# Nine transposes of residual tiles in a two-layer hybrid decoder, moved from TensorE to VectorE's 32x32 squares

## The chip, the cores and the metric

The kernel runs on one core of one Trainium2 chip. The metric is the device time of one execution in microseconds (us), given as the median of several runs.

## What is computed

Two decoder layers on x of 256 tokens by 2048 features, in float32. Each layer adds a token mixer and then a gated feed-forward product to the residual x. The mixer is gated linear attention (GLA) in layer 0 and forgetting attention (FoX) in layer 1. Cut to what matters here:

```
for i in range(DEPTH):                       # DEPTH = 2
    h = rms_norm(x, norm_mix[i])
    x = x + mixer_i(h)                       # ends in ... @ w_o   (2048 x 2048)
    h = rms_norm(x, norm_ffn[i])
    x = x + (silu(h @ w_gate) * (h @ w_up)) @ w_down   # 2048 x 5632, 5632 x 2048
```

`rms_norm` divides by the root mean square over the 2048 features and multiplies by a gain.

## The kernel before

**Products.** Each big product has its 256 tokens as two blocks of 128 rows and is computed in output tiles of 512 columns (`N`). The product's left side is kept transposed, features on partitions: `xt` for a residual, `yt` for a mixer's output, `ht` for the hidden values. To keep float32 precision each operand is split in a high half (rounded to fp32r) and the rest, and three matmuls are made for each piece: high x high, high x low, low x high (lines 336 to 338). The scaling of rows by the norm is applied at the output; the gains are applied when x is transposed.

**Chunks.** Weights stream in chunks of 256 rows by 512 columns (0.5 MB) through four slots. SyncE loads a chunk into `raw` once the low half that was made from the slot's previous chunk is done (line 254). ScalarE rounds it to `w_hi` (`hi`, line 554) once TensorE has used that slot's previous chunk, VectorE subtracts to get `w_lo` (`lo`, line 894), and TensorE makes 12 matmuls with it. A tile has 8 chunks where the inner dimension is 2048 (`CH`) and 22 in the down products (`HCH`, inner dimension 5632). Each engine runs its own written-out order, and semaphores are its only ties to the others. The routine `tile` of each engine goes through a tile's chunks j = 0, 1, 2, ..., and other work is hung on fixed places of it.

**Output products** (`out_and_ffn`, for GLA at about 344 to 435 us and for FoX later). They have four tiles t. When TensorE has finished tile t, VectorE adds the residual (`add_x`, line 927, hung behind low half 2 of the following tile), which gives the new x in `stage`. GpSimd copies it back to `xres`, and ScalarE sums its squares for the norm (`squares`, behind high half 2). Then it has to be transposed for the next product:

- TensorE, at chunk 4 of the following tile, makes eight 128x128 transposes into `tp` in PSUM (`turn`, line 306).
- ScalarE, behind high half 6, writes `xt_hi` = rounded gain x `tp` in four instructions (`turn_x`, line 598).
- VectorE, behind low half 6, writes `xt_lo` = gain x `tp` − `xt_hi` in four instructions (`turn_x`, line 935).
- TensorE waits for both at its chunk 6.

**Hidden tiles.** The feed-forward tiles of `ht` are transposed without TensorE: `swap_h` (line 951) makes 16 VectorE transposes, each for one pair of 32-row and 32-column positions of the four 128x128 pieces of both token blocks, from `stage` to `hraw` (named `ht_raw` in rows). In the first down tile they are hung four each behind low halves 3 to 6. ScalarE and VectorE then read `hraw` (`turn_h`, lines 605 and 960).

**Down products.** Tiles t = 1 to 3 of the first down product carry `add_x` and a TensorE turn of the residual tile t − 1, as the output products do. The last residual tile of each of the three products is turned in the first tile of the next product. The second down product only adds and stores.

## Time and profile before

| | |
|---|---|
| median of 3 runs | 2366.73 us (2366.46 to 2367.95) |
| span of the profiled execution | 2364.5 us |
| TensorE busy | 2343.2 us (99%) |
| VectorE busy | 1405.2 us (59%) |
| ScalarE busy | 1071.0 us (45%) |
| GpSimd busy | 158.8 us (7%) |
| read from HBM | 432 MB, 184 GB/s over the span |

The span runs from the first to the last instruction of the profiled execution; the runs' time is 2.2 us longer. A busy share is an average over the whole span. Which engine sets the time of a stretch is read from the waits of that stretch and from the windows cut out of it. Matmuls overlap in the rows, so a row's duration (0.39 us) is longer than the pace at which they start.

### The profile page before, as it was taken

The numbers are of one execution on the slowest core, as the hardware profiler recorded it, in microseconds if no ns is written. First come the engines' busy times: TensorE is split into PE (matmuls) and PEld (weight loads), VectorE is DVE, ScalarE is ACT, GpSimd is POOL, SyncE is SP. The second block draws the span as 40 slices with busy tenths as digits, with TensorE's granted clock in tenths as the row PEclk, the third lists the DMA queues.
The fourth block names the chain that finished last, engine by engine and source line by source line (L and its number), as shares of the span: only waits on it lengthen the run. The fifth ranks groups of instructions, "written<-read, shape, count | busy, mean of one in ns | idle before, by whom it ended". The sixth has DMA issues, their size and how long they took to land.

```text
span 2364.5 us, 30185 instructions
## 1 busy us (share of the span) xinstructions
PE 2343.2 (99%) x10706; PEld 1946.4 (82%) x10706; DVE 1405.2 (59%) x1562; ACT 1071.0 (45%) x1242; POOL 158.8 (7%) x188
## 2 busy tenths in 40 slices
PE   8999999999999999999999999999999999999999
PEld 6788878888888888888888888888888888888887
DVE  4668555566666676444465555555666666665443
ACT  5444554544444444444444456445444444444332
POOL 2224210000000000000011110001000000000000
PEclk9999999999999999999999999999999999999999
DMA  6455456566666665555667665655666666656664
GB/s 205 137 169 161 142 156 192 187 194 195 190 193 191 197 191 192 192 190 189 181 181 194 173 211 152 169 175 184 193 194 192 193 192 193 192 192 203 203 199 137
DMA packets 228196, 435.57 MB, mean 184 GB/s; under 512 B 17444, under 2 KB 17544, under 8 KB 227992
## 3 DMA queue, kind: packets, MB, share of 16 engines
q1 hardware_dynamic: 223040, 429.97, 58.9%
q0 software_dynamic: 752, 4.21, 0.5%
q8 instruction: 49, 0.80, 0.1%
q10 hardware_dynamic: 4328, 0.37, 0.1%
q14 instruction: 27, 0.22, 0.0%
HBM read 432.38 MB, written 2.11 MB: 184 GB/s over the span
## 4 chain that ended last, share of the span: by engine, by line
PE 98%; DVE 1%; ACT 0%; DMA 0%; issue 0%; POOL 0%; DVEq 0%; ACTq 0%
PE acc L336 31%; PE acc L338 31%; PE acc L337 31%; PE tp L306 1%; PE wk L438 1%; DVE w_lo L894 1%; PE wk L490 0%; PE tp L500 0%; DMA xres<-in_x_dram 0%; PE wk L412 0%; PE wk L349 0%; PE wk L350 0%; PE wk L348 0%; PE wk L516 0%; PE wk L517 0%; PE wk L518 0%
## 5 line engine op out<-in xcount | busy, mean ns | idle before, releaser
L894 DVE TENSOR_TENSOR w_lo<-raw,w_hi 128x1024 fp32r<-128x1024 f32 x816 | 1026.8, 1268 | 756.9 <-ACT w_hi L554 756.7
L554 ACT ACTIVATE w_hi<-raw 128x1024 fp32r<-128x1024 f32 x816 | 861.2, 1060 | 1033.6 <-PE acc L338 992.8
L336 PE MATMUL acc<-w_hi,xt_hi 128*128 128x512 f32 x2304 | 904.8, 393 | 5.5 <-DVE w_lo L894 3.9
L338 PE MATMUL acc<-w_hi,xt_lo 128*128 128x512 f32 x2304 | 898.6, 390 | 0.0
L337 PE MATMUL acc<-w_lo,xt_hi 128*128 128x512 f32 x2304 | 898.2, 390 | 0.0
L336 PEld LDWEIGHTS acc<-w_hi,xt_hi 128*128 128x128 f32 x2304 | 433.3, 188 | 97.9 <-DVE w_lo L894 5.0
L338 PEld LDWEIGHTS acc<-w_hi,xt_lo 128*128 128x128 f32 x2304 | 433.1, 188 | 90.4
L337 PEld LDWEIGHTS acc<-w_lo,xt_hi 128*128 128x128 f32 x2304 | 433.4, 188 | 89.5 <-issue 1.0
L336 PE MATMUL acc<-w_hi,ht_hi 128*128 128x512 f32 x704 | 274.4, 390 | 0.0
L338 PE MATMUL acc<-w_hi,ht_lo 128*128 128x512 f32 x704 | 274.1, 389 | 0.0
L337 PE MATMUL acc<-w_lo,ht_hi 128*128 128x512 f32 x704 | 274.1, 389 | 0.0
L951 DVE STREAM_TRANSPOSE ht_raw<-stage 32x256 f32<-32x256 f32 x352 | 153.4, 436 | 7.1
L336 PEld LDWEIGHTS acc<-w_hi,ht_hi 128*128 128x128 f32 x704 | 132.2, 188 | 27.4
L337 PEld LDWEIGHTS acc<-w_lo,ht_hi 128*128 128x128 f32 x704 | 132.2, 188 | 27.3
L338 PEld LDWEIGHTS acc<-w_hi,ht_lo 128*128 128x128 f32 x704 | 132.2, 188 | 27.3
L336 PE MATMUL acc<-w_hi,yt_hi 128*128 128x512 f32 x256 | 100.5, 393 | 0.0
L338 PE MATMUL acc<-w_hi,yt_lo 128*128 128x512 f32 x256 | 99.8, 390 | 0.0
L337 PE MATMUL acc<-w_lo,yt_hi 128*128 128x512 f32 x256 | 99.7, 389 | 0.0
L1337 POOL COPY xres<-stage 128x1024 f32<-128x1024 f32 x12 | 12.5, 1042 | 1056.0 <-DVE stage L927 1056.0
L338 PEld LDWEIGHTS acc<-w_hi,yt_lo 128*128 128x128 f32 x256 | 48.0, 188 | 10.1
L337 PEld LDWEIGHTS acc<-w_lo,yt_hi 128*128 128x128 f32 x256 | 48.1, 188 | 9.7
L336 PEld LDWEIGHTS acc<-w_hi,yt_hi 128*128 128x128 f32 x256 | 48.1, 188 | 9.6
(174 smaller groups left out, 906.0 us busy)
## 6 DMA issues: line engine op xcount, KB each, us to landing
raw<-in_ffn_w_gate_dram SPq DMA_DIRECT2D x176, 512.0 KB, 4.4
raw<-in_ffn_w_up_dram SPq DMA_DIRECT2D x176, 512.0 KB, 4.3
raw<-in_ffn_w_down_dram SPq DMA_DIRECT2D x176, 512.0 KB, 4.3
raw<-in_fox_w_in_dram SPq DMA_DIRECT2D x128, 512.0 KB, 5.1
raw<-in_gla_w_in_dram SPq DMA_DIRECT2D x96, 512.0 KB, 4.1
raw<-in_gla_w_o_dram SPq DMA_DIRECT2D x32, 512.0 KB, 4.4
raw<-in_fox_w_o_dram SPq DMA_DIRECT2D x32, 512.0 KB, 4.2
xres<-in_x_dram SPq DMA_DIRECT2D x4, 512.0 KB, 7.8
```

What stands on the lines that cost most here:

```text
L306: last = pe.transpose(tp[:, kk, b * P:(b + 1) * P], src[:, b, kk * P:(kk + 1) * P], ident[:, :])
L336: pe.matmul(o, xh, wh, start=(k == 0), stop=False)
L337: pe.matmul(o, xh, wl, start=False, stop=False)
L338: last = pe.matmul(o, xl, wh, start=False, stop=(k == chunks * KC_CHUNK - 1))
L438: last = pe.matmul(wk[:, b, h * P:(h + 1) * P], ks, qs, start=(kf == 0), stop=(kf == FPH - 1))
L554: nc.scalar.activation(w_hi[:, slot, :], raw[:, slot, :], ACT.Copy).then_inc(hi_done, 1)
L894: nc.vector.tensor_tensor(w_lo[:, slot, :], raw[:, slot, :], w_hi[:, slot, :].bitcast(F32), ALU.subtract).then_inc(lo_done, 1)
L951: last = nc.vector.transpose(dst[32 * j:32 * j + 32, :, :, 32 * i:32 * i + 32], src[32 * i:32 * i + 32, :, :, 32 * j:32 * j + 32])
L1337: nc.gpsimd.tensor_copy(xres[:, :, t * N:(t + 1) * N], stage[:, :, :]).then_inc(x_saved, 1)
```

## The change

Tiles 0 to 2 of the residual after each output product, and the same tiles after the first down product, are no longer transposed by TensorE. VectorE makes 16 squares of 32x32 for each, hung four each behind low halves 3 to 6 of the following tile (`four_swaps`, which `down_swaps` is renamed to). `turn_x` of ScalarE and VectorE then reads `hraw` instead of `tp`, and moves from behind half 6 to behind half 7 of the tile, so that on VectorE it stands right ahead of low half 0 of the tile after. The last residual tile of each product is still turned by TensorE. Those are nine turns: three each in the GLA output product, the first down product and the FoX output product. TensorE's output product is written out over its four tiles instead of two rounds of a loop of two.

```diff
@@ TensorE
-                with pe.Fori(0, DT // 2) as i:
-                    for t in range(2):
-                        tile(t, Lin(c_o, 2 * CH, i), t * CH, yt_hi, yt_lo, turn_n=Lin(g_o - 1 + t, 2, i))
+                for t in range(DT):
+                    tile(t % 2, Lin(c_o), t * CH, yt_hi, yt_lo, turn_n=Lin(g_o - 1) if t == 0 else None)
...
                 for t in range(DT):
                     tile(t % 2, Lin(c_down), t * HCH, ht_hi, ht_lo, HCH,
-                         turn_n=Lin(g_down - 1 + t) if t and g_down is not None else None,
                          ready=g_up + FT if t == 0 else None)
@@ ScalarE
                 hi(c, off + 7)
+                if swapped_tile is not None:
+                    swapped_tile()
...
-                    last = nc.scalar.activation(xt_hi[:, k, :], tp[:, kk, :], ACT.Copy,
+                    last = nc.scalar.activation(xt_hi[:, k, :], src[:, kk, :], ACT.Copy,
...
-                         first_turn if t == 0 else lambda: turn_x(g_o + t - 1, gain, t - 1))
+                         first_turn if t == 0 else None,
+                         swapped_tile=(lambda: turn_x(g_o + t - 1, gain, t - 1, hraw)) if t else None)
@@ VectorE
+                if swapped_tile is not None:
+                    swapped_tile()
...
-                        out=xt_lo[:, k, :], in0=tp[:, kk, :], scalar=gcol[:, gain + k:gain + k + 1],
+                        out=xt_lo[:, k, :], in0=src[:, kk, :], scalar=gcol[:, gain + k:gain + k + 1],
...
-                for t in range(DT):
-                    tile(Lin(c_o), t * CH, first if t == 0 else lambda: add_o(t - 1),
-                         first_turn if t == 0 else lambda: turn_x(g_o + t - 1, gain, t - 1))
+                def four_swaps(n):
+                    return lambda j: swap_h(n, 4 * (j - 3), 4) if 3 <= j < 7 else None
+
+                tile(Lin(c_o), 0, first, first_turn)
+                for t in range(1, DT):
+                    tile(Lin(c_o), t * CH, lambda: add_o(t - 1), swaps=four_swaps(Lin(g_o + t - 1)),
+                         swapped_tile=lambda: turn_x(g_o + t - 1, gain, t - 1, hraw))
...
-                             lambda: turn_x(g_down + t - 1, GAIN_MIX1, t - 1), chunks=HCH)
+                             chunks=HCH, swaps=four_swaps(Lin(g_down + t - 1)),
+                             swapped_tile=lambda: turn_x(g_down + t - 1, GAIN_MIX1, t - 1, hraw))
```

VectorE's order in the second tile of the GLA output product, before. `stage` is the new residual tile, `tp` the PSUM tile that TensorE transposes into:

```order
L927 TENSOR_TENSOR stage<-acc,xres 128x1024
L894 TENSOR_TENSOR w_lo<-raw,w_hi 128x1024 x4
L935 SCALAR_TENSOR_TENSOR xt_lo<-tp,gcol,xt_hi 128x256 x4
L894 TENSOR_TENSOR w_lo<-raw,w_hi 128x1024 x4
L927 TENSOR_TENSOR stage<-acc,xres 128x1024
```

The same place after the change, with the lines of the changed kernel:

```order
L932 TENSOR_TENSOR stage<-acc,xres 128x1024
L896 TENSOR_TENSOR w_lo<-raw,w_hi 128x1024
L956 STREAM_TRANSPOSE ht_raw<-stage 32x2x4x32 x4
L896 TENSOR_TENSOR w_lo<-raw,w_hi 128x1024
L956 STREAM_TRANSPOSE ht_raw<-stage 32x2x4x32 x4
L896 TENSOR_TENSOR w_lo<-raw,w_hi 128x1024
L956 STREAM_TRANSPOSE ht_raw<-stage 32x2x4x32 x4
L896 TENSOR_TENSOR w_lo<-raw,w_hi 128x1024
L956 STREAM_TRANSPOSE ht_raw<-stage 32x2x4x32 x4
L896 TENSOR_TENSOR w_lo<-raw,w_hi 128x1024
L940 SCALAR_TENSOR_TENSOR xt_lo<-ht_raw,gcol,xt_hi 128x256 x4
L896 TENSOR_TENSOR w_lo<-raw,w_hi 128x1024 x3
```

Sixteen transposes now stand between the low halves 3 to 7, and the four `xt_lo` have moved behind low half 7.

ScalarE's order in the same tile, before:

```order
L590 ACTIVATE act,sumsq<-stage 128x512 x2
L554 ACTIVATE w_hi<-raw 128x1024 x4
L598 ACTIVATE xt_hi<-tp,gcol 128x256 x4
L554 ACTIVATE w_hi<-raw 128x1024 x4
L590 ACTIVATE act,sumsq<-stage 128x512 x2
```

And after:

```order
L590 ACTIVATE act,sumsq<-stage 128x512 x2
L552 ACTIVATE w_hi<-raw 128x1024 x5
L598 ACTIVATE xt_hi<-ht_raw,gcol 128x256 x4
L552 ACTIVATE w_hi<-raw 128x1024 x3
L590 ACTIVATE act,sumsq<-stage 128x512 x2
```

The four `xt_hi` have moved behind one more high half, and read `ht_raw`.

TensorE's order at chunk 4 of the same tile, before; `yt` is the transposed output of the mixer, `REGISTER_ALU` counts for the loop:

```order
L338 MATMUL acc<-w_hi,yt_lo_53 128x512
L73 REGISTER_ALU
L306 MATMUL tp<-ident,stage 128x128 x8
L73 REGISTER_ALU
L336 MATMUL acc<-w_hi,yt_hi_52 128x512
```

And after:

```order
L336 MATMUL acc<-w_hi,yt_hi_52 128x512
L337 MATMUL acc<-w_lo,yt_hi_52 128x512
L338 MATMUL acc<-w_hi,yt_lo_53 128x512
L336 MATMUL acc<-w_hi,yt_hi_52 128x512
L337 MATMUL acc<-w_lo,yt_hi_52 128x512
```

Nothing is left there but the matmuls, and the register instructions of the loop are gone with it.

## Rows read from the trace of the kernel before

**Rows 1.** The page: the span, the engines, and TensorE's granted clock in 40 slices.
```profile
span 2364.5 us, 30185 instructions
...
PE 2343.2 (99%) x10706; PEld 1946.4 (82%) x10706; DVE 1405.2 (59%) x1562; ACT 1071.0 (45%) x1242; POOL 158.8 (7%) x188
...
PEclk9999999999999999999999999999999999999999
```
**Rows 2.** Chain by engine; TensorE's waits, 0 to 121 us (us, times, longest).
```profile
PE 98%; DVE 1%; ACT 0%; DMA 0%; issue 0%; POOL 0%; DVEq 0%; ACTq 0%
...
PE acc L336 <- DVE w_lo L894: 3.9, 3, 2.5
```
**Rows 3.** Windows: from:to length, busy us of each engine, PEclk, DMA share, GB/s.
```profile
366.97:389.65 22.68, 22.68 (x105) 18.85 (x104) 12.41 (x13) 11.05 (x16) 1.04 (x1) 1.00 0.61 194
389.65:412.31 22.66, 22.66 (x106) 18.85 (x104) 12.42 (x13) 11.05 (x16) 1.04 (x1) 1.00 0.57 181
...
914.61:936.37 21.76, 21.76 (x98) 18.02 (x96) 19.09 (x27) 9.44 (x9) 0.00 (x0) 1.00 0.60 194
```
**Rows 4.** Timeline about a turn (start us, us, instruction, [idle before <- releaser]).
```profile
377.62 0.40 PE L338 MATMUL acc<-w_hi,yt_lo 128*128 128x512 f32 x1
377.85 1.04 PE L306 MATMUL tp<-ident,stage 128*128 128x128 f32 x8
378.65 0.47 PE L336 MATMUL acc<-w_hi,yt_hi 128*128 128x512 f32 x1
```
**Rows 5.** Timeline of VectorE and ScalarE in one tile of the GLA output product.
```profile
367.17 1.22 DVE L927 TENSOR_TENSOR stage<-acc,xres 128x1024 f32<-128x1024 f32 x1 [0.34 <-PE acc L338]
...
370.75 2.36 DVE L894 TENSOR_TENSOR w_lo<-raw,w_hi 128x1024 fp32r<-128x1024 f32 x2 [2.35 <-ACT w_hi L554]
...
378.93 1.57 ACT L598 ACTIVATE xt_hi<-tp,gcol 128x256 fp32r<-128x256 f32 x4 [2.48 <-PE tp L306]
...
380.53 1.66 DVE L935 SCALAR_TENSOR_TENSOR xt_lo<-tp,gcol,xt_hi 128x256 fp32r<-128x256 f32 x4 [2.83 <-ACT xt_hi L598]
...
382.11 1.22 DVE L894 TENSOR_TENSOR w_lo<-raw,w_hi 128x1024 fp32r<-128x1024 f32 x1
```
**Rows 6.** Timeline of the first down tile, where VectorE has four squares a chunk.
```profile
919.06 1.23 DVE L894 TENSOR_TENSOR w_lo<-raw,w_hi 128x1024 fp32r<-128x1024 f32 x1
...
920.31 1.78 DVE L951 STREAM_TRANSPOSE ht_raw<-stage 32x256 f32<-32x256 f32 x4
...
922.11 1.23 DVE L894 TENSOR_TENSOR w_lo<-raw,w_hi 128x1024 fp32r<-128x1024 f32 x1
...
926.42 1.79 DVE L951 STREAM_TRANSPOSE ht_raw<-stage 32x256 f32<-32x256 f32 x4
...
928.25 1.06 ACT L605 ACTIVATE ht_hi<-ht_raw 128x1024 fp32r<-128x1024 f32 x1 [1.44 <-DVE ht_raw L951]
```
**Rows 7.** Groups of instructions, shapes apart (count | busy us, mean ns | idle us before).
```profile
L554 ACT ACTIVATE w_hi<-raw 128x1024 fp32r<-128x1024 f32 x816 | 861.2, 1060 | 1033.6 <-PE acc L338 992.8 <-DMA raw<-in_fox_w_in_dram 34.1 <-DMA raw<-in_gla_w_in_dram 3.8
...
L951 DVE STREAM_TRANSPOSE ht_raw<-stage 32x256 f32<-32x256 f32 x352 | 153.4, 436 | 7.1
...
L1002 DVE SCALAR_TENSOR_TENSOR stage<-acc,rstd,act 128x512 f32<-128x512 f32 x44 | 31.0, 747 | 11.1 <-PE acc L338 11.1
...
L605 ACT ACTIVATE ht_hi<-ht_raw 128x1024 f32 x20 | 20.9, 1044 | 0.0
...
L1134 DVE SCALAR_TENSOR_TENSOR stage<-gla_o,o_rstd,gla_silu_r 128x512 f32<-128x512 f32 x8 | 5.6, 745 | 0.0
...
L612 ACT ACTIVATE yt_hi<-tp 128x1024 fp32r<-128x1024 f32 x4 | 4.1, 1024 | 7.4 <-PE tp L306 7.4
```
**Rows 8.** Line 255, the weight loads issued in 340 to 480 us.
```profile
DMA to landing us min/median/max: 3.3/4.3/6.4
```
**Rows 9.** Timeline around a wait of TensorE for a low half.
```profile
113.89 5.58 DVE L894 TENSOR_TENSOR w_lo<-raw,w_hi 128x1024 fp32r<-128x1024 f32 x1
...
114.03 0.50 PE L336 MATMUL acc<-w_hi,xt_hi 128*128 128x512 f32 x1 [2.51 <-DVE w_lo L894]
...
114.36 0.39 PE L337 MATMUL acc<-w_lo,xt_hi 128*128 128x512 f32 x1
```
**Rows 10.** Windows of TensorE alone, just behind that wait.
```profile
115.00:118.40 3.40, 3.40 (x9) 0.53 0.50 154
```

More of the change, by code:

```diff
@@ L554, in hi, with tile @@
                 nc.scalar.activation(w_hi[:, slot, :], raw[:, slot, :], ACT.Copy).then_inc(hi_done, 1)
-            def tile(c, off, empty, turned_tile=None, mid=None, chunks=CH, after_8=None):
+            def tile(c, off, empty, turned_tile=None, mid=None, chunks=CH, after_8=None, swapped_tile=None):
                 for j in range(3):
@@ L592, in squares, with turn_x @@
                 last.then_inc(squared, 1)
-            def turn_x(n, gain, t):
+            def turn_x(n, gain, t, src=tp):
                 ac.wait_ge(turned, n + 1)
@@ L668, in out_and_ffn @@
                     else:
-                        tile(Lin(c_down), t * HCH, lambda: squares(g_down + t - 1, after, t - 1),
-                             lambda: turn_x(g_down + t - 1, (GAIN_MIX0, 0, GAIN_MIX1, 0)[after], t - 1), chunks=HCH)
+                        tile(Lin(c_down), t * HCH, lambda: squares(g_down + t - 1, after, t - 1), chunks=HCH,
+                             swapped_tile=lambda: turn_x(g_down + t - 1, (GAIN_MIX0, 0, GAIN_MIX1, 0)[after], t - 1,
+                                                         hraw))
             def load_narrow(dst, src, which):
@@ L895, in lo, with tile @@
                                         ALU.subtract).then_inc(lo_done, 1)
-            def tile(c, off, empty=None, turned_tile=None, mid=None, chunks=CH, late=None, swaps=None, after_8=None):
+            def tile(c, off, empty=None, turned_tile=None, mid=None, chunks=CH, late=None, swaps=None, after_8=None,
+                     swapped_tile=None):
                 for j in range(8):
@@ L928, in add_x, with turn_x @@
                                         ALU.add).then_inc(staged, 1)
-            def turn_x(n, gain, t):
+            def turn_x(n, gain, t, src=tp):
                 ve.wait_ge(tp_hi, n + 1)
@@ L1014, in up_swaps @@
                     return lambda j: swap_h(n, 10 + 2 * j, 2) if j < 3 else None
-                def down_swaps(n):
-                    return lambda j: swap_h(n, 4 * (j - 3), 4) if 3 <= j < 7 else None
                 tile(Lin(c_up), 2 * CH, lambda: hidden(Lin(0)), swaps=gate_swaps(Lin(g_up)))
@@ L1028, in out_and_ffn @@
                         n = Lin(g_up + FT - 1)
-                        tile(Lin(c_down), 0, lambda: hidden(Lin(FT - 1)), chunks=HCH, swaps=down_swaps(n),
+                        tile(Lin(c_down), 0, lambda: hidden(Lin(FT - 1)), chunks=HCH, swaps=four_swaps(n),
                              after_8=lambda: turn_h(n, Lin(FT - 1)))
```

## The prediction

> **What bounds the kernel now.** I read the page first: TensorE is busy 99% of the span and holds its full clock [rows 1], and the chain that ended last is 98% TensorE [rows 2]. Next the waits: in its first 121 us TensorE waited for a low half of the weights three times [rows 2], and behind them the view lists no wait of it at all. So from the first output product on, the time is the number of TensorE instructions times their pace. VectorE and ScalarE work beside it, and have to hand over each chunk of weights before TensorE gets to it.
>
> **Removed from TensorE.** Nine calls of `turn`, of eight transposes each: tiles 0 to 2 of the residual in both output products and in the first down product. Their price on the path comes from the windows, which are cut at the starts of tiles of eight chunks (96 matmuls). Two tiles with a turn take 22.68 and 22.66 us; the first eight chunks of the first down product, without one, take 21.76 us [rows 3]. The difference, 0.91 us (mean of 0.92 and 0.90), is what a turn costs. The timeline says the same from near by: the last matmul ahead of a turn starts at 377.62 and the first behind it at 378.65, 1.03 us instead of one pace of 0.227 (21.76 / 96), and the following chunk loses the remaining tenth [rows 4]. TensorE is busy throughout in all three windows, so nothing hides a turn and nothing comes late behind it. Nine times 0.91 is 8.2 us. The `Fori` of two tiles, now written out, costs nothing: the two windows of 22.68 and 22.66 lie in different rounds of it, and the down window is written-out code at the same pace.
>
> **Added to VectorE.** Sixteen squares per tile, four each behind the low halves 3 to 6. The first down product has exactly this pattern already: four squares take 1.78 us, and low half plus four squares step by 3.05 us (919.06 to 922.11) [rows 6]. TensorE takes 2.72 us a chunk (21.76 / 8). So VectorE loses 0.33 us a chunk there, in a stretch in which it had idled: it works 12.4 of 22.7 us in an output tile [rows 3], and 16 squares at 0.446 are 7.1 us. Whether that is hidden is not read from 12.4 + 7.1 < 21.8 but from the chain of one tile, since VectorE also waits for ScalarE in it. Counted from the start of `add_x`:
> - `add_x` to the start of low half 3, over ScalarE's squares for the norm and its high half: 370.75 − 367.17 = 3.58 [rows 5];
> - four times low half and squares, 4 × 3.05 = 12.20, which ends at 15.78;
> - ScalarE starts 0.04 after the last square [rows 6] and its four `xt_hi` take 1.57 [rows 5]; low half 7 runs beside them. VectorE follows 0.03 behind (380.53 after 378.93 + 1.57), and its first low half of the next tile starts 1.58 later (382.11) [rows 5]: that is at 19.00;
> - that low half ends at 20.23; two more steps of 1.13 (2.36 for two, less 1.23) and one of 1.25 bring the next `add_x` at 22.51.
>
> `add_x` starts 0.20 after the tile's first matmul (366.97 and 367.17). The first swapped tile thus hands over the next tile's chunk 0 at 20.43, and TensorE asks for it at 21.76: 1.33 us to spare. But the chain of 22.51 is longer than the tile of 21.76, so each further tile starts 0.75 us later. In an output product three swapped tiles follow each other: 1.33, 0.58, −0.17 to spare. At the third, which is the start of the gate/up tiles, TensorE waits 0.17, and a wait costs about 0.14 for the handing over and 0.10 for a first matmul at 0.33 instead of 0.23 (the start at 114.03 while VectorE had gone on to its next low half at 113.89, and the next matmul at 114.36) [rows 9]; together 0.4 us. In the down product a tile has 22 chunks, the low halves behind the squares catch up 1.5 us each, and each swapped tile is like the first: nothing is lost.
>
> **Changed readers.** `turn_x` now reads SBUF instead of PSUM, which no row shows in this form. On VectorE the nearest pair has 512 elements and two inputs: 745 ns from SBUF and 747 from PSUM [rows 7], so I take no difference. On ScalarE the nearest pair has 1024 elements: 1044 from SBUF and 1024 from PSUM, and the high half from SBUF takes 1060 [rows 7]. I bound the four instructions by 0 and 4 × 0.037 = 0.15 us a tile. With 0.15 the three margins are 1.18, 0.28, −0.62, and a product loses 0.62 + 0.24 = 0.9 us. I take 0.7, between 0.4 and 0.9 and nearer to the upper, as the rows from SBUF are all slower. Below nothing: if the two readers together are 0.15 us faster a tile, the margins are 1.48, 0.88, 0.28 and nothing is lost. Here the Trainium skill bears on the sum ("VectorE: DVE Perf Modes", the section on the TRN2 errata): its table of fixed costs gives VectorE 62 cycles less from SBUF than from PSUM, and ScalarE 52 more. By it, as an estimate, a tile's chain would be 0.26 us shorter and 0.17 longer, and the third margin would be just above zero. The rows disagree on VectorE (745 against 747) and roughly agree on ScalarE (20 to 37 ns of its 43).
>
> **Other queues.** SyncE frees a slot of `raw` when its low half is done, so loads start later by what VectorE is late, up to 3 us. A chunk lands 4.3 us after its issue, 6.4 at most in this stretch [rows 8]. The tightest is high half 3, behind low half 7 of the tile before: that ends some 17.3 into the chain, and high half 3 is next wanted at 22.5 + 2.5 = 25.0, 7.7 later. It fits. GpSimd's copy of `stage` runs in VectorE's wait behind `add_x`, as before. TensorE still waits for `xt_lo` only through the low halves queued behind it, which is the wait priced above.
>
> **The sum.** 8.2 − 2 × 0.7 = 6.8 us. The profiled execution spans 2364.5 us and would come to 2357.7; the median of the runs, 2366.73, is 2.2 us above its span, and becomes 2360.0.
>
> **Rivals.**
> 1. Nothing lost, 9 × 0.91 alone: 2358.5. For it speaks that TensorE is late by only 0.17 us with equal readers; against it, ScalarE's rows. Chance 0.22.
> 2. A load comes late as well. A landing above 7.7 us behind a late low half delays high half 3 and with it the whole late chain; each costs a product about 1 us more: 2361 to 2362. The maximum of 6.4 in this stretch speaks against it. Chance 0.12.
> 3. The waits bring the clock down. After a pause of 2.5 us the profile shows a granted clock of 0.53, that is, mostly its lower level of 1.2 GHz, from 115.0 to 118.4 [rows 9, 10], which costs 3.4 × 0.47 = 1.6 us. If the short waits did this too, on the two products: 2360.0 + 3.2 = 2363.2, within 0.2%. Against it: the waits forecast are a quarter as long. Chance 0.05.
> 4. Slower: VectorE becomes the bound of the output products. TensorE has to wait 8.2 + 4.7 = 12.9 us in the six output tiles, 6.5 a product; with 1.3 to spare at the start that needs (6.5 + 1.3) / 3 = 2.6 over the tile of 21.76, a chain of 24.4 instead of 22.5. It decides where a square costs 0.56 us instead of 0.446, say because it now falls together with other engines' reads of `stage` and `ht_raw`. At 0.6 us a square the chain is 25.0 and the time 2366.7 − 8.2 + 2 × (9.7 − 1.3) = 2375.3. Against it: all 352 squares of the profile stand in one group with a mean of 436 ns [rows 7]. Chance 0.03. The Trainium skill's rule for a 128x128 transpose (same page, the rules for kernel authors) is to use TensorE where PSUM will do as the destination, which would forbid this change; here the row shows why it doesn't hold by itself, since a turn's 0.91 us lie on the path and the 7.1 us of squares mostly don't.
>
> That the turns stay is no rival: the order of instructions has nine fewer.
>
> **How the numbers follow.** The forecast, 2360.0 with its own range 2359.4 (0.4 a product) to 2360.5 (0.9), has 0.56; the four rivals have 0.22, 0.12, 0.05 and 0.03; 0.02 is left for a larger gain. The range goes from rival 1 less the spread of single runs (0.5) to the middle of rival 2: 2358.0 to 2361.6. A difference of 0.2%, 4.7 us, is about what a measurement of this kernel can tell from none. Faster than 2362.0: forecast, rivals 1, 2 and the rest, with a little off for rival 2's tail: 0.90. Same: 0.07. Slower: 0.03.
>
> **What would show it.** TensorE's tile windows in the three products at 21.76 instead of 22.67 confirm the main term. Right: one short wait of TensorE for a low half at the start of gate/up after each output product, `add_x` of the second and third swapped tile 0.95 and 1.7 us after their tile's first matmul instead of 0.20, none in the down product. Wrong: waits inside the output tiles, squares longer than 0.45 us, ScalarE waiting for a load of the output weights, or a PEclk digit below 9 in a later slice.

## The result, and the profile after

| | before | after |
|---|---|---|
| median (range), 20 runs each, us | 2366.72 (2366.28 to 2370.18) | 2363.15 (2361.01 to 2365.87) |
| span of the profiled execution, us | 2364.5 | 2359.9 |
| its own time, us | 2366.7 | 2361.7 |
| TensorE busy, matmuls | 2343.2, 10706 | 2335.8, 10634 |
| VectorE busy | 1405.2 | 1470.8 |

The ratio of after to before is 0.9982, with a 95% interval of 0.9976 to 0.9988. That is 3.6 us faster in the medians: about half of the 6.7 us forecast, and outside the forecast range, which ended at 2361.6. It is less than the 0.2% (4.7 us) that the prediction took as what a measurement can tell from none, though the interval excludes no difference. The profiled execution is 4.6 us shorter in span. The runs of every kernel here, before included, fall in steps of about 1.5 and 3 us, which stem from one place near 120 us (read in the last section), so that medians of few runs are uncertain by that.

The page of after:

```profile
span 2359.9 us, 30082 instructions
...
PE 2335.8 (99%) x10634; PEld 1938.2 (82%) x10634; DVE 1470.8 (62%) x1706; ACT 1070.0 (45%) x1242; POOL 158.7 (7%) x188
...
PEclk9999999999999999999999999999999999999999
...
PE 96%; DVE 2%; DMA 1%; ACT 1%; issue 0%; POOL 0%; SPq 0%; ACTq 0%; DVEq 0%
```

72 matmuls are gone, nine turns of eight. The clock holds. But the chain that ended last, 98% TensorE before [rows 2], has 2% of VectorE in it instead of 1%, and 1% each of DMA and ScalarE where it had none.

**The tiles of the output product.** Windows of after, cut at the first matmul of the tiles as in [rows 3]; columns as there:

```profile
367.22:388.98 21.76, 21.76 (x98) 18.02 (x96) 18.35 (x29) 10.98 (x16) 1.04 (x1) 1.00 0.48 153
388.98:410.74 21.76, 21.76 (x98) 18.02 (x97) 18.56 (x29) 10.98 (x16) 1.04 (x1) 1.00 0.61 193
410.74:432.62 21.88, 21.88 (x97) 17.83 (x96) 18.67 (x30) 10.87 (x16) 1.04 (x1) 1.00 0.62 192
432.62:435.48 2.86, 2.86 (x14) 2.36 (x13) 2.86 (x3) 0.00 (x0) 0.00 (x0) 1.00 0.49 150
```

The two tiles that took 22.68 and 22.66 take 21.76, the pace of the tile without a turn. VectorE works 18.4 to 18.7 us in them instead of 12.4. The third ends 0.12 late, and the first chunk of the gate/up tiles takes 2.86 instead of 2.72: together 0.26 us. Set beside each other chunk by chunk (a chunk from its first matmul to the next one's), the two traces show each of the nine turns gone with 0.90 to 0.93 us, 8.2 us in all.

VectorE in the first swapped tile, from its timeline (columns as in [rows 4]):

```profile
367.42 1.22 DVE L932 TENSOR_TENSOR stage<-acc,xres 128x1024 f32<-128x1024 f32 x1 [0.34 <-PE acc L338]
371.00 1.23 DVE L896 TENSOR_TENSOR w_lo<-raw,w_hi 128x1024 fp32r<-128x1024 f32 x1 [2.36 <-ACT w_hi L552]
372.14 1.78 DVE L956 STREAM_TRANSPOSE ht_raw<-stage 32x256 f32<-32x256 f32 x4
...
383.12 1.22 DVE L896 TENSOR_TENSOR w_lo<-raw,w_hi 128x1024 fp32r<-128x1024 f32 x1
384.87 1.68 DVE L940 SCALAR_TENSOR_TENSOR xt_lo<-ht_raw,gcol,xt_hi 128x256 fp32r<-128x256 f32 x4 [0.52 <-ACT xt_hi L598]
386.46 3.49 DVE L896 TENSOR_TENSOR w_lo<-raw,w_hi 128x1024 fp32r<-128x1024 f32 x3
389.87 1.22 DVE L932 TENSOR_TENSOR stage<-acc,xres 128x1024 f32<-128x1024 f32 x1
...
412.30 1.23 DVE L932 TENSOR_TENSOR stage<-acc,xres 128x1024 f32<-128x1024 f32 x1
...
434.75 1.22 DVE L932 TENSOR_TENSOR stage<-acc,xres 128x1024 f32<-128x1024 f32 x1
```

It is the forecast chain: `add_x`, a wait for the high half, four times low half and four squares, low half 7, a wait for ScalarE's `xt_hi`, `xt_lo`, then the next tile. From `add_x` to `add_x` it takes 22.45 us, 0.69 more than a tile. The three later `add_x` start 0.89, 1.56 and 2.13 us behind their tile's first matmul (at 388.98, 410.74 and 432.62). The readers, in the groups of after:

```profile
L956 DVE STREAM_TRANSPOSE ht_raw<-stage 32x256 f32<-32x256 f32 x496 | 216.2, 436 | 9.4
...
L598 ACT ACTIVATE xt_hi<-ht_raw,gcol 128x256 fp32r<-128x256 f32 x36 | 15.4, 498 | 37.4 <-DVE ht_raw L956 37.4
L940 DVE SCALAR_TENSOR_TENSOR xt_lo<-ht_raw,gcol,xt_hi 128x256 fp32r<-128x256 f32 x36 | 15.1, 482 | 4.7 <-ACT xt_hi L598 4.7
L940 DVE SCALAR_TENSOR_TENSOR xt_lo<-tp,gcol,xt_hi 128x256 fp32r<-128x256 f32 x28 | 11.6, 478 | 19.5 <-ACT xt_hi L598 19.5
L598 ACT ACTIVATE xt_hi<-tp,gcol 128x256 fp32r<-128x256 f32 x28 | 11.0, 475 | 17.4 <-PE tp L306 17.4
```

A square still takes 436 ns. ScalarE pays 23 ns an instruction for reading SBUF (498 against 475), VectorE 4 (482 against 478).

**Where the rest went.** TensorE's waits in after, 121 to 2364 us:

```profile
PE acc L336 <- DVE w_lo L896: 2.2, 2, 1.6
```

There were none in before. Both lie at 1388 to 1396 us, in the FoX value product, which the change does not touch. It is the third of the FoX mixer's four input products (query, key, value, output gate). Beside it, GpSimd stores `minus_c` to DRAM and reads it back broadcast over all partitions as `fox_bias`, 2 MB. After's timeline there, of GpSimd, ScalarE, VectorE and TensorE:

```profile
1365.11 0.77 POOL L1417 DMA_DIRECT2D minus_c<-fox_z  x1 [1.02 <-DVE fox_z L1236]
...
1372.48 0.57 POOL L1419 DMA_DIRECT2D fox_bias<-minus_c  x1 [6.60 <-DMA minus_c<-fox_z]
...
1385.36 2.22 ACT L552 ACTIVATE w_hi<-raw 128x1024 fp32r<-128x1024 f32 x2 [6.39 <-DMA raw<-in_fox_w_in_dram]
...
1385.69 2.02 POOL L1423 TENSOR_SCALAR_AFFINE_SELECT fox_bias<-fox_bias 128x2048 f32<-128x2048 f32 x1 [12.63 <-DMA fox_bias<-minus_c]
1386.46 3.46 DVE L896 TENSOR_TENSOR w_lo<-raw,w_hi 128x1024 fp32r<-128x1024 f32 x2 [6.23 <-ACT w_hi L552]
...
1388.83 0.50 PE L336 MATMUL acc<-w_hi,xt_hi 128*128 128x512 f32 x1 [0.57 <-DVE w_lo L896]
...
1393.84 3.89 ACT L552 ACTIVATE w_hi<-raw 128x1024 fp32r<-128x1024 f32 x4
...
1396.19 0.50 PE L336 MATMUL acc<-w_hi,xt_hi 128*128 128x512 f32 x1 [1.63 <-DVE w_lo L896]
```

While the broadcast runs, one weight load leaves ScalarE waiting 6.39 us; TensorE uses up what is ready and waits 0.57 us. VectorE's two low halves behind it take 3.46 us instead of 2.36, as a part of them runs beside GpSimd's `AFFINE_SELECT` (the causal mask of `fox_bias`), which ends at 1387.71. ScalarE and VectorE then turn to the mixer's softmax, as their written order has it, and four high halves come late behind that: 1.63 us. With the handing over, the chunks there take 0.73 + 0.13 + 1.79 + 0.15 = 2.8 us more than in before. ScalarE's waits in the same stretch, before (1364 to 1391 us) and after (1359 to 1391):

```profile
ACT w_hi L554 <- DMA raw<-in_fox_w_in_dram: 7.8, 4, 3.6
```

```profile
ACT w_hi L552 <- DMA raw<-in_fox_w_in_dram: 15.2, 6, 6.4
```

The loads were late already before the broadcast was issued. TensorE's windows from 24.4 to 34.4 us behind the first matmul of this product, 1343.75 in before and 1338.80 in after (length, PE busy, PEclk, DMA share, GB/s), first before, then after:

```profile
1368.19:1378.19 10.00, 10.00 (x46) 1.00 0.65 241
```

```profile
1363.24:1373.24 10.00, 10.00 (x46) 1.00 0.74 185
```

The DMA engines are busy for a larger share and move a quarter less, in the same stretch of the program. So the balance is −8.2 (turns) + 0.5 (0.26 in each of two output products) + 2.8 (FoX value product) = −4.9, and the spans differ by 4.6. Why those loads are slower is what the experiments are about.

### The profile page after: what moved, and what is told of

The parts are those of the page before. It is cut to its first block, busy times and chain, and to the rows that moved or that the text cites. A ratio compares the mean times of both kernels' runs of the same rounds, so it can differ in the third digit from the quotient of the medians.

```text
span 2359.9 us, 30082 instructions
## 1 busy us (share of the span) xinstructions
PE 2335.8 (99%) x10634; PEld 1938.2 (82%) x10634; DVE 1470.8 (62%) x1706; ACT 1070.0 (45%) x1242; POOL 158.7 (7%) x188
## 4 chain that ended last, share of the span: by engine, by line
PE 96%; DVE 2%; DMA 1%; ACT 1%; issue 0%; POOL 0%; SPq 0%; ACTq 0%; DVEq 0%
PE acc L336 31%; PE acc L338 31%; PE acc L337 31%; PE wk L436 1%; DVE w_lo L896 1%; PE tp L306 1%; DMA raw<-in_fox_w_in_dram 1%; PE wk L488 0%; PE tp L498 0%; DMA xres<-in_x_dram 0%; ACT w_hi L552 0%; PE wk L410 0%; PE wk L349 0%; PE wk L350 0%; PE wk L348 0%
## 5 line engine op out<-in xcount | busy, mean ns | idle before, releaser
L956 DVE STREAM_TRANSPOSE ht_raw<-stage 32x256 f32<-32x256 f32 x496 | 216.2, 436 | 9.4
```

Source lines behind the costliest of these rows:

```text
L956: last = nc.vector.transpose(dst[32 * j:32 * j + 32, :, :, 32 * i:32 * i + 32], src[32 * i:32 * i + 32, :, :, 32 * j:32 * j + 32])
```

## The experiments

Twenty-two to 33 runs of the kernel before stand beside each set; its medians are 2366.56, 2366.85, 2366.47 and 2367.09. The ratios below are to the runs beside them, with 95% intervals. "The FoX loss" is by how much the FoX value product's chunks are longer than in before. It is read from a kernel's one profiled execution, and others of the same kernel can differ from it.

### First set: the parts apart

**a1_after_again**: the changed kernel once more.

> The changed kernel as it is, beside the others of this set. Theory A (the missing 3 to 4 us are lost where the FoX value tiles' weight loads meet the 2 MB broadcast load of fox_bias): waits of TensorE for a low half between the start of the FoX value product and about 45 us behind it, 2 to 6 us in total, and about 0.5 us at the two starts of gate/up; time 2361 to 2366. Theory B (the loss is VectorE's lateness in the output products, larger in other executions than in the one profiled): the waits at the starts of gate/up are 1 to 2 us each.

Measured: 2362.45 us (2361.31 to 2364.98), ratio 0.998 (0.9971 to 0.9989). The FoX loss is 4.1 us. There is one longer wait here in place of the two; the timeline of TensorE:

```profile
1396.05 0.50 PE L336 MATMUL acc<-w_hi,xt_hi 128*128 128x512 f32 x1 [2.25 <-DVE w_lo L896]
...
1397.31 0.48 PE L338 MATMUL acc<-w_hi,xt_lo 128*128 128x512 f32 x1
1397.60 0.63 PE L336 MATMUL acc<-w_hi,xt_hi 128*128 128x512 f32 x1
1398.02 0.63 PE L337 MATMUL acc<-w_lo,xt_hi 128*128 128x512 f32 x1
```

```profile
1397.60:1400.15 2.55, 2.55 (x7) 0.50 0.83 240
```

After 2.25 us of waiting, the matmuls from 1397.60 follow each other by 0.42 us instead of 0.23: the window shows a granted clock of 0.50, the lower level of 1.2 GHz. It lasts to about 1400.9, and the last chunk loses 1.74 us by it instead of 0.15. In the profiled execution of after, whose longest wait is 1.63 us, the clock stayed at 1.00. GpSimd's select hardly meets VectorE here: the low half beside it takes 1.34 us instead of 1.23. So the loss does not need it.

**b1_written_out_only**: the kernel before with TensorE's output product written out, turns kept. Nothing else.

```diff
-                with pe.Fori(0, DT // 2) as i:
-                    for t in range(2):
-                        tile(t, Lin(c_o, 2 * CH, i), t * CH, yt_hi, yt_lo, turn_n=Lin(g_o - 1 + t, 2, i))
+                for t in range(DT):
+                    tile(t % 2, Lin(c_o), t * CH, yt_hi, yt_lo, turn_n=Lin(g_o - 1 + t))
```

> The kernel before with TensorE's two rounds of the output products' loop written out as four tiles, turns kept: 335 more instructions of code, no other work. Theory C (the longer code of TensorE moves its instruction loads, and these disturb the weight loads): slower than before by 2 to 5 us. Theories A and B: the same as before, 2366.5 to 2367.

Measured: 2370.7 us (2369.2 to 2372.57), ratio 1.0015 (1.0006 to 1.0024). Its waits of TensorE at 1340 to 1410 us, and the window:

```profile
PE acc L336 <- DVE w_lo L893: 2.5, 1, 2.5
```

```profile
1370.14:1380.14 10.00, 10.00 (x46) 1.00 0.74 193
```

```profile
1404.00:1407.30 3.30, 3.30 (x9) 0.50 0.76 229
```

This is the loss, 4.4 us of it, with no square and no turn changed: the same instructions run in the same order on every engine, but for the loop's register instructions on TensorE. Some 1.7 of the 4.4 us are the lower clock behind the wait of 2.5 us, as in a1 (the last window). Only TensorE's code is longer, by 374 instructions in the built kernel (two more tiles with their turns in each of two output products, 416 matmuls and transposes, less what the loop needed). The 335 of the expectation is not this kernel's difference. That writing out the loop costs nothing is the step of the prediction that failed.

**b2_output_only**: the squares in the two output products only; the down product as before.

```diff
                     tile(t % 2, Lin(c_down), t * HCH, ht_hi, ht_lo, HCH,
+                         turn_n=Lin(g_down - 1 + t) if t and g_down is not None else None,
...
-                             chunks=HCH, swaps=four_swaps(Lin(g_down + t - 1)),
-                             swapped_tile=lambda: turn_x(g_down + t - 1, GAIN_MIX1, t - 1, hraw))
+                             lambda: turn_x(g_down + t - 1, GAIN_MIX1, t - 1), chunks=HCH)
```

> Squares only in the two output products (six turns removed), the first down product as before. By the price of a turn alone 6 x 0.91 = 5.5 us less, less 0.5 for two waits at gate/up: 5.0 us below before if nothing else is lost. Theory A: 1 to 4 us of it missing again, in the FoX value product. Theory B: missing at the starts of gate/up.

Measured: 2365.4 us (2364.26 to 2367.68), ratio 0.9993 (0.9984 to 1.0002), so no difference by its interval. The FoX loss is 2.9 us. Six turns less (5.4) with 0.5 and 2.9 lost should leave 2.0; the lowest times differ by 2.0 (2364.26 and 2366.25), the medians by 1.2.

**b3_down_only**: the squares in the first down product only; TensorE's output product in its loop.

```diff
-                for t in range(DT):
-                    tile(t % 2, Lin(c_o), t * CH, yt_hi, yt_lo, turn_n=Lin(g_o - 1) if t == 0 else None)
+                with pe.Fori(0, DT // 2) as i:
+                    for t in range(2):
+                        tile(t, Lin(c_o, 2 * CH, i), t * CH, yt_hi, yt_lo, turn_n=Lin(g_o - 1 + t, 2, i))
...
-                    tile(Lin(c_o), t * CH, lambda: add_o(t - 1), swaps=four_swaps(Lin(g_o + t - 1)),
-                         swapped_tile=lambda: turn_x(g_o + t - 1, gain, t - 1, hraw))
+                    tile(Lin(c_o), t * CH, first if t == 0 else lambda: add_o(t - 1),
+                         first_turn if t == 0 else lambda: turn_x(g_o + t - 1, gain, t - 1))
```

> Squares only in the first down product (three turns removed), TensorE's loop kept. 3 x 0.91 = 2.7 us below before if nothing else is lost. Theory B: exactly that, no loss, since no output product is swapped. Theory A: the FoX value product may lose here too, so between 2.7 faster and 1 us slower. Theory C: no loss, as the code of TensorE is not longer.

Measured: 2363.9 us (2363.62 to 2366.56), ratio 0.9987 (0.9978 to 0.9996). Three turns give 2.66 us in the medians, 0.89 each, and 2.75 in the trace. TensorE waits for nothing in the FoX stretch. One third of the change alone brings most of what the whole brings.

### Second set: code length or broadcast

**c1_code_behind**: the kernel before, with two rounds of TensorE's gate/up loop of layer 1 written out. The 384 additional instructions all lie behind the FoX value product.

```diff
-                with pe.Fori(1, FT) as i:
+                first = 1 if g_down is not None else 3
+                for i in range(1, first):
+                    tile(0, Lin(c_up + i * 2 * CH), 0, xt_hi, xt_lo)
+                    tile(1, Lin(c_up + i * 2 * CH), CH, xt_hi, xt_lo)
+                with pe.Fori(first, FT) as i:
```

> The kernel before, with TensorE's gate/up loop of layer 1 entered two rounds later and these two rounds written out: 384 more rows of code, all of it behind the FoX value product in the program, no other work. Theory C1 (longer code changes where the weights lie in HBM, or how they are read, for the whole program): the FoX value product loses 3 to 4 us although nothing ahead of it has changed; 2370 us. Theory C2 (TensorE's own instruction loads around that stretch disturb the weight loads): nothing ahead of the stretch is different, so 2366.5 us.

Measured: 2370.76 us (2368.96 to 2372.88), ratio 1.0017 (1.0007 to 1.0026). Its waits of TensorE at 1340 to 1410 us, and its window:

```profile
PE acc L336 <- DVE w_lo L898: 2.2, 1, 2.2
```

```profile
1371.12:1381.12 10.00, 10.00 (x46) 1.00 0.75 189
```

The loss is there again, from code that runs only later. So the loading of the additional instructions is not what gets in the way: they are not due yet, and in the trace's packets two instruction loads of 16 KB fall into this stretch in c1 (1358.8, 1389.5) as in before (1355.7, 1386.0). The FoX loss is 2.4 us. Another 1.2 us are lost at about 1187 us, near the start of the FoX input products, where ScalarE waits up to 5.3 us for one of their loads (2.9 in before). The window shows TensorE's clock at 1.00 here also behind the wait of 2.2 us:

```profile
1404.00:1407.40 3.40, 3.40 (x20) 1.00 0.58 183
```

**c2_after_code_behind**: the same edit on the changed kernel.

> The changed kernel with the same two rounds of layer 1's gate/up written out, 384 more rows on top of its own 335. Theory C1: the placement moves once more, so the loss in the FoX value product changes, to any value between 0 (2358.9 us in all) and 6 us. Theory C2: as the changed kernel, 2362 to 2363.5.

Measured: 2362.49 us (2359.94 to 2363.51), ratio 0.998 (0.997 to 0.9989). The loss is 1.3 us in the profiled execution, which is the fastest of the ten by 1.5 us; by the median it is more, about that of the changed kernel. It has not grown with the length. Its window shows the DMA engines at a share of 0.90 for 167 GB/s, yet another pattern. Longer code does not simply mean slower.

**d1_after_bias_split**: the changed kernel, with the 2 MB broadcast cut in four loads of 4 heads; the second to fourth each wait until TensorE has used a later chunk. GpSimd's select behind the load is cut in four with it, and VectorE waits for each quarter by itself.

```diff
-            po.dma_start(bias[:, :, :], c_dram.rearrange("(a h) t -> a h t", a=1).to_broadcast([P, FH, S])).then_inc(bias_landed, 16)
-            po.wait_ge(bias_landed, 16)
...
+            for g in range(4):
+                if g:
+                    po.wait_ge(chunk_used, C_FV + CH + 4 + 8 * (g - 1))
+                po.dma_start(bias[:, 4 * g:4 * g + 4, :],
+                             c_dram[4 * g:4 * g + 4, :].rearrange("(a h) t -> a h t", a=1).to_broadcast([P, 4, S])) \
+                    .then_inc(bias_landed, 16)
+                po.wait_ge(bias_landed, 16 * (g + 1))
```

> The changed kernel with GpSimd's 2 MB broadcast load of fox_bias made as four loads of four heads each, the second to fourth put off by 8 to 24 chunks. Theory A (the loss needs the collision of the weight loads with that broadcast): TensorE's waits in the FoX value product go and 2358.5 to 2359.3 us remain, 8.2 less 0.5 below before. If the weight loads are late by themselves: still above 2361.

Measured: 2359.11 us (2359.06 to 2360.75), ratio 0.9966 (0.9954 to 0.9979). Its window, which is still the slow pattern, and GpSimd's timeline:

```profile
1364.75:1374.75 10.00, 10.00 (x46) 1.00 0.72 186
```

```profile
1374.46 0.57 POOL L1423 DMA_DIRECT2D fox_bias<-minus_c  x1 [7.06 <-DMA minus_c<-fox_z]
1383.10 0.65 POOL L1428 TENSOR_SCALAR_AFFINE_SELECT fox_bias<-fox_bias 128x512 f32<-128x512 f32 x1 [8.07 <-DMA fox_bias<-minus_c]
1383.70 0.56 POOL L1423 DMA_DIRECT2D fox_bias<-minus_c  x1
...
1398.24 0.55 POOL L1423 DMA_DIRECT2D fox_bias<-minus_c  x1 [9.42 <-PE acc L338]
```

TensorE waits for nothing from 1340 to 1410 us. The slow loads alone do no harm; it takes the broadcast in one piece beside them. (The edit also cuts the select, but a1 has the loss without its help.) Without the loss the change is worth 7.7 us, which is 8.2 − 0.5.

**d2_before_bias_split**: the same edit on the kernel before.

> The kernel before with the same split. It has no loss in that stretch in most runs, so the split brings nothing: 2366.3 to 2366.7, perhaps without the runs of 2368 to 2370. A difference to d1 of 7.4 to 8.0 us would be the pure effect of the change.

Measured: 2366.99 us (2366.53 to 2369.36), ratio 1.0001 (0.9991 to 1.0011). Where there is no loss the split brings nothing. The changed kernel is 7.9 us faster than before when both have the split.

### Third set: the chain, and other things that might shift the loads

**e1_more_squares**: d1, with three more squares in each swapped tile of the output products, whose results go into a place of `masks` that is not read afterwards.

```diff
+                        elif 3 <= j:
+                            swap_h(n, 4 * (j - 3), 3)
+                            nc.vector.transpose(
+                                masks[0:32, 1 + 2 * (j - 3):3 + 2 * (j - 3), :].rearrange("p b (k c) -> p b k c", c=32),
+                                stage[:, :, :].rearrange("p b (k c) -> p b k c", c=P)[0:32, :, :, 0:32])
+                            swap_h(n, 4 * (j - 3) + 3, 1)
...
-                    tile(Lin(c_o), t * CH, lambda: add_o(t - 1), swaps=four_swaps(Lin(g_o + t - 1)),
+                    tile(Lin(c_o), t * CH, lambda: add_o(t - 1), swaps=five_swaps(Lin(g_o + t - 1)),
```

> The changed kernel with the split bias load, and three more squares (written to an unused place) in each swapped tile of the two output products. By the chain of a tile (22.45 us from one add_x to the next in the trace of the changed kernel, 1.3 us to spare at the first, low half 0 late by 0.07 at the third): the chain becomes 22.45 + 3 x 0.446 = 23.8, the last lateness 0.07 + 3 x 1.34 = 4.1 and with three restarts of 0.1 to 0.15 some 4.4 a product instead of 0.26; 2359.1 + 8.3 = 2367.4 us. If VectorE's busy time in a tile is what counts (12.4 + 7.1 + 1.3 = 20.8 us of 21.76): nothing lost, 2359.1.

Measured: 2367.95 us (2367.14 to 2370.08), ratio 1.0006 (0.9996 to 1.0015). TensorE's waits, 121 to 2364 us:

```profile
PE acc L336 <- DVE w_lo L896: 3.1, 8, 0.5
```

18 squares of 0.45 us, 8.0 us of work for VectorE, cost 8.8 us over d1 in the medians and 8.1 in the lowest times; in the traces each of the two output products takes 4.0 us longer than in d1. They do so though VectorE should still be idle for 1.9 us of each tile (21.76 − 18.5 − 1.34). Once the chain from `add_x` to `add_x` is longer than the tile and the slack at the start is used up, each microsecond on VectorE's part of it is one of the kernel.

**e2_readers_later**: d1, with `turn_x` of the output products behind the first half of the next tile, so that low half 0 goes ahead of it.

```diff
+                    if j == 0 and early is not None:
+                        early()
...
-                         swapped_tile=lambda: turn_x(g_o + t - 1, gain, t - 1, hraw))
+                         early=(lambda: turn_x(g_o + t - 2, gain, t - 2, hraw)) if t > 1 else None)
```

> The changed kernel with the split bias load, and turn_x of the output products' swapped tiles put behind the first half of the next tile instead of ahead of it. By the chain the next tile's chunk 0 is then handed over 3.3 us earlier, and the two waits at the starts of gate/up, 0.26 us each, go: 2358.6 us. If these are no waits for VectorE: 2359.1 as before.

Measured: 2358.84 us (2358.62 to 2361.42), ratio 0.9968 (0.9956 to 0.9981). In the trace the loss at the start of gate/up is gone in both layers, 0.27 us each against d1. The time moves by 0.3 us, inside what the steps of single runs blur, so it does not settle the forecast 0.5; the profiled execution also loses 0.6 us to a late load at 1184 us. The 0.26 us read from the windows was real and small.

**c3_dram_tensor**: the kernel before with its one internal DRAM tensor a megabyte larger, which is meant to move what lies behind it in memory.

```diff
-        c_dram = nc.dram_tensor("minus_c", [FH, S], F32, kind="Internal").ap()
+        c_dram = nc.dram_tensor("minus_c", [FH * 65, S], F32, kind="Internal").ap()[0:FH, :]
```

> The kernel before, with the internal DRAM tensor minus_c allocated 1 MB larger and only its first 16 KB used; no instruction differs. If the place of the weights in HBM makes the loss in the FoX value product, and if this tensor moves them: 2369 to 2371 us, and other packet durations of the FoX weights. If neither moves: 2366.5 us, which leaves open where the code length acts.

Measured: 2367.38 us (2366.31 to 2369.31), ratio 1.0001 (0.9992 to 1.0011); window of 234 GB/s at a share of 0.63, no FoX loss. This size isn't what acts. Whether anything moved by it the trace can't show, as it has no addresses.

**h1_after_rolled**: the changed kernel with TensorE's down products as a loop of two rounds of two tiles, which makes TensorE's code 960 instructions shorter in the built kernel. The broadcast is whole again.

```diff
-                for t in range(DT):
-                    tile(t % 2, Lin(c_down), t * HCH, ht_hi, ht_lo, HCH,
-                         ready=g_up + FT if t == 0 else None)
+                with pe.Fori(0, DT // 2) as i:
+                    for t in range(2):
+                        tile(t, Lin(c_down, 2 * HCH, i), t * HCH, ht_hi, ht_lo, HCH,
+                             ready=g_up + FT if t == 0 else None)
```

> The changed kernel with TensorE's two down products as two rounds of a loop of two tiles each, which the removed turns allow: its code is 962 rows shorter than the changed kernel's and 627 shorter than that of before. The bias load is not split. If a longer code brings the loss: it goes, 2358.7 to 2359.2 us. If any shift of the code draws a new pattern: anything from 2358.7 to 2365.

Measured: 2360.4 us (2358.86 to 2362.74), ratio 0.9974 (0.9964 to 0.9985); its profiled span is 2357.1. The median lies above the 2358.7 to 2359.2 expected; the profiled run, at 2358.86, lies within, and the others are up to 1.5 and 3 us above it, as the steps are. Its window:

```profile
1363.26:1373.26 10.00, 10.00 (x46) 1.00 0.91 249
```

Shorter code takes the FoX loss away in this execution without a touch on the broadcast: TensorE waits for nothing there. The loads move 249 GB/s instead of 185. The output product is written out here as in the changed kernel, so what goes with the loss is TensorE's whole code and not that loop.

### Fourth set: whose code, and the whole

**c4_sync_code**: the kernel before, with the eight rounds of SyncE's gate/up loads of layer 1 written out.

```diff
+                done = 8 if layer else 0
+                for i in range(done):
+                    for j in range(2 * CH):
+                        load((w_gate, w_up)[j // CH][layer], j % CH * KC_CHUNK * P, i * N,
+                             Lin(c_up + 2 * CH * i), j)
-                with sp.Fori(0, FT) as i:
+                with sp.Fori(done, FT) as i:
```

> The kernel before with eight rounds of SyncE's gate/up load loop of layer 1 written out (128 more loads in its code, the same loads in the same order); TensorE's code unchanged. If any longer code shifts how the FoX weights are read: 2368.5 to 2371 us and other packet durations of these weights. If only TensorE's code does it: 2366.5 us.

Measured: 2367.9 us (2366.28 to 2369.94), ratio 1.0001 (0.9992 to 1.0011); window of 247 GB/s at 0.66, no FoX loss, and its lowest time is that of before. Longer code of SyncE does not bring the slow loads.

**d3_written_out_bias_split**: b1 and the split broadcast of d1 together.

> The kernel before with TensorE's output product written out (2370.7 us by itself) and the split bias load. If the collision with the broadcast is what makes the longer code cost anything: 2366.3 to 2366.8 us. If the longer code costs on its own: above 2369.

Measured: 2367.06 us (2366.65 to 2369.47), ratio 1.0 (0.9991 to 1.001). The window is b1's (191 GB/s at 0.74), TensorE waits for nothing. All of b1's 4 us are gone, so they need the broadcast in one piece, the slow loads alone don't bring them.

**f1_all**: the changed kernel with the split broadcast, the later readers of e2 and the loop of h1.

> The changed kernel with the split bias load, the readers moved behind the next tile's first half, and TensorE's down products as a loop. By the sum: 2366.4 - 9 x 0.89 = 2358.4 with nothing lost, within 0.3 us of the version without the loop, since with the split there is nothing left for the loop to save. If the loop costs register work between matmuls: 0.5 to 1 us more.

Measured: 2359.08 us (2358.28 to 2359.9), ratio 0.9968 (0.9956 to 0.998); its profiled span is 2356.6, and TensorE waits for nothing from 121 us on. Three runs are at 2358.3 to 2358.5, as expected, and three at 2359.7 to 2359.9, a step above. It beats both kernels, by 8.0 and about 4 us, and so do d1 and e2; the three cannot be told apart.

What TensorE's code length goes with, in the window from 24.4 to 34.4 us behind the first matmul of the FoX value product. The instructions are those of the built kernels, each loop's body counted once:

| TensorE's instructions in the program | kernels | GB/s | DMA share | FoX loss, us |
|---|---|---|---|---|
| 5508 | h1 | 249 | 0.91 | 0 |
| 5508, broadcast split | f1 | 260 | 0.89 | 0 |
| 6154 to 6184 | before, b3, c3, c4 | 234 to 247 | 0.63 to 0.66 | 0 |
| 6184, broadcast split | d2 | 237 | 0.63 | 0 |
| 6468 to 6568 | after, a1, b1, b2, c1 | 182 to 193 | 0.73 to 0.75 | 2.4 to 4.4 |
| 6468 to 6558, broadcast split | d1, d3, e1, e2 | 183 to 191 | 0.72 to 0.74 | 0 |
| 6852 | c2 | 167 | 0.90 | 1.3 |

**What stays open.** Why the length of TensorE's code changes how fast another engine's weight loads are served. A longer code might move the weights or buffers to other places in memory. That would fit, also with speed and loss not going in step with the length; but the traces show no addresses, so this is argued, not shown. Excluded as the cause are the squares (b1), the running of the additional code (c1), this one size of the internal DRAM tensor (c3) and the length of SyncE's code (c4).

## Why the prediction was wrong, point by point

- **What bounds the kernel**: right. TensorE waits for nothing in before behind 121 us, and what is taken from it is gained.
- **A turn is worth 0.91 us, nine are worth 8.2**: right. 0.90 to 0.93 in the trace; 0.89 each in b3, by time.
- **"The `Fori` of two tiles, now written out, costs nothing: the two windows of 22.68 and 22.66 lie in different rounds of it, and the down window is written-out code at the same pace."** This is the step that failed. Its evidence is true and stays true: the pace inside the written-out product is 21.76 in after as well. But it answers only what the loop costs where it runs. b1 makes this edit alone and is 4.1 us slower than before; its trace shows 4.4 us lost in the FoX value product, which no line of the change touches, 1.7 of it by the lower clock behind the wait. d3 takes the broadcast's collision away and the 4 us with it. The sum, 8.2 − 1.4, lacked a term of about 4 us (4.0 between after and d1 by the medians, 2.8 and 4.1 in the traces of after and a1). It missed by only 3.1, since the loss of the output products was put 0.9 too high.
- **Squares hidden beside the tile, by the chain and not by busy time**: right, but for the size of what is left over (next point). The chain is 22.45 us (forecast 22.51 with equal readers), `add_x` follows at 0.89 and 1.56 (forecast 0.95 and 1.7), and in the down product nothing is lost. e1 confirms the rule: 18 squares more are 8.8 us more.
- **The loss of 0.7 us per output product**: the right place and mechanism, oversized. It is 0.26. The low half 0 of gate/up starts at 431.34 and ends at 432.56; TensorE would ask for it at 410.74 + 21.76 = 432.50. It is late by 0.06 instead of 0.17 to 0.62, and the other 0.20 are put down to the handing over (forecast 0.24). The third low half of a tile steps by 1.13 and not 1.25, and each tile of the chain is 0.06 to 0.2 shorter than forecast, which counts three times.
- **Changed readers**: within the bounds. ScalarE's block of four takes 1.71 instead of 1.57 us, +0.14 of the 0.15 allowed. For VectorE the rows from SBUF and PSUM are equal (482 and 478 ns), as the pair of 512 elements was [rows 7]. The Trainium skill ("VectorE: DVE Perf Modes", the TRN2 errata) would have made VectorE 62 cycles an instruction faster; the trace disagrees. For ScalarE its 52 cycles, an estimated 43 ns, are measured as 23.
- **"It fits" for the loads of the output products**: right for these: no wait of ScalarE's high halves delays TensorE there. The question was asked of the stretch that the change touches, not of a stretch where before already had ScalarE waiting 7.8 us for loads.
- **Rival 1 (nothing lost, 2358.5, 0.22)**: of the terms that it names it was nearly right: with the collision gone d1 is at 2359.1, between it and the forecast of 2360.0.
- **Rival 2 (a load comes late as well, 2361 to 2362, 0.12)**: the kind of event that happened, in another place, for another cause and some three times its price. Its row, landings of 6.4 us at most, was read in 340 to 480 us only.
- **Rival 3 (the waits bring the clock down, 2363.2, 0.05)**: its mechanism shows in a1, after a wait of 2.25 us, and in b1, after one of 2.5, and costs 1.6 and 1.7 us there; not at the waits that it was built on, and not in after's profiled execution, with waits of 0.57 and 1.63. Its time was the nearest to the median, by luck.
- **Rival 4 (VectorE becomes the bound, 0.03)**: no. A square stays at 436 ns. e1 shows what it would have looked like: many short waits in the output tiles.
- **The rule for 128x128 transposes** from the Trainium skill (same page, the rules for kernel authors), to use TensorE where PSUM will do: the rows speak against it here. In d1 nine turns given to VectorE are worth 7.7 us, since they lie on TensorE's path and the squares don't.

## What to carry to other kernels

An edit that only changes how the code is written down, such as a loop written out, is a term of its own: time it alone, and vary the new kernel's code length too, before a gain or a loss is put down to what the change was for. Whether added work is hidden is read from the chain of its engine, from one fixed point of a tile to the same point of the next; if that is longer than the tile, each further tile takes slack away, and busy share tells nothing of it. Look through the whole trace of before for the stretch with the least slack against loads, also where the change does nothing, and cut a large broadcast beside it in pieces that wait for their turn.

## What the runs showed of the hardware that was not expected

- In one and the same stretch of 10 us the weight loads moved at 234 to 260 GB/s or at 167 to 193, along with the length of TensorE's code, also of code that runs only afterwards. Longer SyncE code and a larger internal DRAM tensor left them at 247 and 234. The link is shown for these kernels; its cause is open.
- A broadcast of 2 MB to 128 partitions, 12 us long, can leave a 0.5 MB weight load late by over 6 us for its reader; cut in four it did not delay TensorE, even with the slow loads.
- TensorE's clock did not follow from the length of a wait alone. Behind waits of 2.25 us (a1) and 2.5 us (b1) it fell to 1.2 GHz within a chunk and then rose again; behind waits of 1.63 us (after) and 2.2 us (c1) it stayed at 2.4 GHz. At 114 us TensorE waits 2.5 us in before and in d2: in before the clock is 0.53 from 115.0 to 118.4 [rows 10], in d2 it is 1.00 there.
- In the profiled executions the steps between runs come from that. At about 120 us TensorE waits for `gla_kT`, which VectorE starts at 119.40 in before, at 119.55 in d2 and at 119.58 in c3. In before the low clock falls ahead of this wait, which is then only 1.6 us long, and costs next to nothing. In d2 (span 2366.4) TensorE is there sooner, waits 3.1 us, and the clock is low behind the wait, for 1.5 us more; in c3 (span 2367.6) it stays low to 126.4, for 2.8 us more. Windows of d2, then of c3:

```profile
115.00:118.40 3.40, 2.19 (x10) 1.00 0.47 154
120.40:123.00 2.60, 2.60 (x6) 0.50 0.69 199
```

```profile
120.40:123.80 3.40, 3.40 (x8) 0.50 0.70 167
123.80:126.40 2.60, 2.60 (x7) 0.50 0.89 325
```

- VectorE's low half, 1.23 us by itself, was slower beside GpSimd's `AFFINE_SELECT` in some traces: two of them took 3.46 us in after, one 2.30 in b1, but one only 1.34 in a1.
- A `scalar_tensor_tensor` of 256 elements on VectorE takes 482 ns from SBUF and 478 from PSUM; ScalarE's activation 498 and 475.
